# Moving 32 modulation tiles from TensorE to VectorE in a two-layer hybrid backbone

### What is the reference?

```python
for l in range(DEPTH):
    last = l == DEPTH - 1
    mod_x = einsum('bd,de->be', silu(c), w_mod[l]) + b_mod[l]        # w_mod[l]: 1024 x 3072
    shift_x, scale_x, gate_x = split(mod_x, 3)
    mod_c = einsum('d,de->e', silu(c_ctx), w_mod[l]) + b_mod[l]
    shift_c, scale_c, gate_c = split(mod_c, 3)
    hx = rms_norm(x, norm_w[l]) * (1.0 + scale_x) + shift_x
    hc = rms_norm(ctx, norm_w[l]) * (1.0 + scale_c) + shift_c
    px, pc = project(hx, w_in[l]), project(hc, w_in[l])
    attn_x = latent_attention(q_x, k_x, v_x, k_c, v_c, attn_sink[l])
    out_x = mixer_output(px, attn_x, ...)   # gated convolution + attention, sigmoid gates, w_o
    if not last:
        out_c = mixer_output(pc, context_attention(...), ...)
        ctx = ctx + gate_c * out_c
    x = x + gate_x * out_x
return rms_norm(x, final_norm_w)
```

### Which lines change?

The 32 tiles of w_mod that the opening doesn't need (layer 0's gates, layer 1's shifts, scales and gates) are stored transposed, so that a partition holds one output channel and its 1,024 inputs. VectorE multiplies such a tile with a row of silu(c), copied to all 128 partitions, and sums it along the row in the same instruction: two passes a tile (c and c_ctx), one for layer 1's gates, 56 in all. The product goes to PSUM (pS) and is not used. The rows of c and c_ctx come in one load of 1 MB once the convolution's buffers are free, and ScalarE and VectorE make silu of them in five parts. Layer 0's gates and layer 1's shifts and scales (48 passes) stand in the plan behind layer 0's attention, among the slots of gb and wb; layer 1's gates (8 passes) behind layer 1's attention. PSUM's pM then holds only the opening's columns.

```diff
             if layer == 0:
-                firsts = [(0, 2 * KT, KT), (1, 0, PACK), (1, PACK, PACK)]
+                jobs = [("silu", r) for r in range(ROW_PARTS)]
+                for i in range(2 * KT, 3 * KT):
+                    t = self.new_tile("mod", 0, i)
+                    jobs += [("pass", t, 0), ("pass", t, 1)]
+                jobs.append(("gates", 0))
+                for i in range(2 * KT):
+                    t = self.new_tile("mod", 1, i)
+                    jobs += [("pass", t, 0), ("pass", t, 1)]
+                jobs.append(("scales", 1))
             else:
-                firsts = []
+                jobs = [("pass", self.new_tile("mod", 1, i), 0) for i in range(2 * KT, 3 * KT)] + [("gates", 1)]
...
             def modulate(n=1):
...
+                while n > 0 and jobs and convolved and (attended or jobs[0][0] == "silu"):
+                    it.append(jobs.pop(0))
+                    n -= 1
+
+            def among(slots, each=1):
+
+                for n, slot in enumerate(slots):
+                    it.append(slot)
+                    if layer == 0:
+                        modulate(each)
+                if layer:
+                    modulate()
...
                 for kind, j in (("gb", 2 * i), ("gb", 2 * i + 1)):
-                    it += self.tile(kind, layer, j)
-                    modulate(1)
+                    among(self.tile(kind, layer, j), 2)
                 wb = self.tile("wb", layer, i)
...
-                    it += wb
-                if i < KT // 2 - 1:
-                    modulate()
+                    among(wb)
...
             for t in plan.tiles:
+                if t.raw == plan.rows_before:
+                    sp.wait_ge(y_lo, 2 * CT)
+                    sp.dma_start(silu_r[:].rearrange("p s d -> p (s d)"), crow_in).then_inc(crow_got, 16)
                 load(t)
...
+                elif kind == "silu":
+
+                    r = item[1]
+                    row, tanh = row_part(r)
+                    act.wait_ge(crow_got, 16)
+                    wait(act, crow_ready, r - 1)
+                    act.activation(tanh, row, ACT.Tanh, scale=0.5).then_inc(crow_tanh, 1)
...
+                elif kind == "silu":
+
+                    row, tanh = row_part(item[1])
+                    dve.wait_ge(crow_tanh, item[1] + 1)
+                    dve.scalar_tensor_tensor(out=row, in0=tanh, scalar=1.0, in1=row, op0=ALU.add, op1=ALU.mult)\
+                        .then_inc(crow_ready, 1)
+                elif kind == "pass":
+
+                    t, n = item[1:]
+                    wait_raw(dve, t)
+                    dve.wait_ge(crow_ready, ROW_PARTS)
+                    wait(dve, pass_done, plan.pass_at[t, n])
+                    dve.wait_ge(pt_lo, rounds_of(1 if t.layer and t.i >= 2 * KT else 0))
+                    dve.scalar_tensor_tensor(
+                        out=pS[:, 0:D], in0=raw_tile(t), scalar=0.5, in1=silu_r[:, n], op0=ALU.mult, op1=ALU.mult,
+                        accum_out=modv[:, t.layer, t.i, n:n + 1]).then_inc(pass_done, 1)
...
                     pe.wait_ge(sq_added, added_before(0, KT, n))
+                    pe.wait_ge(pass_done, plan.passes_before["scales", 1])
                     pe.wait_ge(pt_lo, next(st for st in plan.steps if st.layer == layer).rounds0)
                     pe.matmul(pS[:, n * BANK:n * BANK + w], ones[:], acc[:, a:a + w],
                               start=True, stop=True).then_inc(sum_done, 1)
```

More of the change, by code:

```diff
@@ L63 @@
 V_SEL = V_EDGE + 4
-PACK = 12
-V_ALL = V_SEL + 2 * PACK
+V_ALL = V_SEL + 4
 RAW = 4
@@ L76 @@
 MID = 5
+ROW_PART = KEYS // 2
+ROW_PARTS = -(-2 * D // ROW_PART)
 class Part:
@@ L117, in __init__ @@
         self.n, self.layer, self.tiles = n, layer, tiles
-        self.rows_after = self.sum_after = 0
-    def early(self):
-        return self.n < KT
+        self.sum_after = 0
 class Step:
@@ L144, in __init__ @@
         self.items, self.tiles, self.pairs, self.steps = [], [], [], []
-        self.mods = self.sums = self.rounds = 0
+        self.mods = self.sums = self.rounds = self.passes = 0
         self.build()
@@ L187, in build @@
         it = self.items
-        due = []
         for layer in range(DEPTH):
@@ L195, in build @@
                 todo += [("ga", 2 * i), ("ga", 2 * i + 1), ("wa", i)]
-            rows = []
             if layer == 0:
-                firsts = [(0, 2 * KT, KT), (1, 0, PACK), (1, PACK, PACK)]
-            else:
-                firsts = []
-            owed = []
+                jobs = [("silu", r) for r in range(ROW_PARTS)]
[7 more added lines that the diff above has]
+                jobs.append(("scales", 1))
+            else:
+                jobs = [("pass", self.new_tile("mod", 1, i), 0) for i in range(2 * KT, 3 * KT)] + [("gates", 1)]
+            convolved, attended = [], []
             begun = []
@@ L216, in fill @@
                         conv.append(slot[1])
+                    if (slot[1].kind, slot[1].i) == ("B", CT - 1) and not begun:
+                        convolved.append(slot[1])
                     n -= 1 if slot[1].kind != "wa" or layer else 0.5
@@ L284, in build @@
                 qs = [queries(pair) for pair in range(3)]
[L285 to L288, removed]
+                it += [wc[0], ("stat", 1, 0), wc[1], wc[2], ("rstd", 1, 0), wc[3], ("own",)]
                 qs.append(queries(3))
@@ L325, in build @@
                         fill(1)
+            attended.append(it[-1])
             while begun or todo:
@@ L346, in build @@
                     modulate()
-            if layer == 0:
-                modulate(sum(size for _, _, size in firsts) + len(rows))
+            modulate(len(jobs))
         it.append(("final",))
@@ L353, in number @@
         slots = ring = ropes = rotated = stacks = splits = tanhs = 0
-        self.mods_before = {}
+        self.mods_before, self.passes_before, self.pass_at = {}, {}, {}
         self.th_tiles = []
@@ L361, in number @@
                 t.begins = t.ends = n
-                if item[2] == 0:
-                    item[1].rows_after = len(self.mods_before)
             if item[0] == "modsum":
                 item[1].sum_after, self.sums = len(self.mods_before), self.sums + 1
-            if item[0] in ("modk", "modv"):
+            if item[0] == "modk":
                 self.mods_before[item] = self.sums
+            if item[0] == "pass":
+                t = item[1]
+                if t.begins is None:
+                    t.begins = n
+                self.pass_at[t, item[2]] = self.passes
+                t.ends, self.passes = n, self.passes + 1
+                t.mod = self.passes
+            if item[0] in ("gates", "scales"):
+                self.passes_before[item] = self.passes
             if item[0] == "slot":
@@ L401, in number @@
         at = {("row", item[1].n) if item[0] == "row" else item: n for n, item in enumerate(self.items)
-              if item[0] == "norm0" or item[0] == "row" and item[1].early() and item[2]}
+              if item[0] == "norm0" or item[0] == "row" and item[2]}
         opening = [(at["row", j], at["row", j]) for j in range(WS)] + [(at["row", KT - 1], at["norm0", KT - 2])]
@@ L416, in number @@
             t.raw = n
-        self.tables_after = max(t.raw for pair in self.pairs if pair.early() for t in pair.tiles)
-        early = {t.raw for pair in self.pairs if pair.early() for t in pair.tiles}
+        early = {t.raw for pair in self.pairs for t in pair.tiles}
+        self.tables_after = max(early)
         last_split = [[t for t in self.split if t.ws() == w][-1] for w in range(WS)]
@@ L444, in number @@
             before.append(t)
+        last_b = max(n for n, item in enumerate(self.items) if item[0] == "slot" and item[1].kind == "B"
+                     and item[1].layer == 0)
+        self.rows_before = next(t.raw for t in self.tiles if self.raw_before[t.raw]
+                                and (self.raw_before[t.raw].begins if self.raw_before[t.raw].split
+                                     else self.raw_before[t.raw].ends) > last_b)
         self.mid_last = [users[n][-1] for n in range(RAW + MORE + EARLY, RAW + MORE + EARLY + MID)]
@@ L472, in v_blocks, with build @@
     return list(range(KEYS // BLK)) if layer == 0 else [1, 2, 3, CTX_BLK, CTX_BLK + 1]
-def build(nc, plan, xs_in, xo_in, vec_in, cos_in, sin_in, mask_in, wt, out):
+def build(nc, plan, xs_in, xo_in, vec_in, cos_in, sin_in, mask_in, crow_in, wt, out):
     stack = ExitStack()
@@ L530, in build @@
                   [("cb", [P, STORE + 2], F32), ("cu", [P, STORE + 2], F32), ("cv", [P, STORE], F32),
-                   ("th", [P, STORE], F32)])
+                   ("th", [P, STORE], F32)],
+                  [("acc__", [P, KEYS], F32), ("silu_r", [P, 2, D], F32)])
+        silu_r = z4["silu_r"]
         yS, xs, yf, h_own, x_own = (z1[n] for n in ("yS", "xs", "yf", "h_own", "x_own"))
@@ L557, in build @@
         slot_read = sems("slot_read", BANKS + 2)
```

(62 more changed lines are left out.)

### What did one profiled run look like?

One profiled execution on the slowest core, in us unless ns is written; L12 is line 12 of the kernel. 1 busy time (PEld: TensorE's weight loads), 2 busy tenths in 40 slices (PEclk: granted clock), 3 DMA queues, 4 the chain that ended last, 5 costly groups with the idle time before them and its releaser, 6 DMA issues.

```text
span 722.1 us, 15299 instructions; the slowest of 8 cores (708.9 to 722.1 us)
## 1 busy us (share of the span) xinstructions
PE 677.4 (94%) x5336; PEld 653.2 (90%) x5336; DVE 390.3 (54%) x879; ACT 263.2 (36%) x565; POOL 26.3 (4%) x21
## 2 busy tenths in 40 slices
PE   2799999999999999999999999998999798999995
PEld 1589999998999999999999989998998797999995
DVE  1577776477575776476446223416437765555313
ACT  3436534335243443353324111234335433233112
POOL 0000000000000000000000000000055200000000
PEclk9899999999999999999999879987989887999987
DMA  8992213121223111411335952341554507666741
GB/s 220 336 313 101 89 59 117 46 102 61 78 96 118 59 59 62 145 59 63 114 117 157 309 204 83 106 166 59 195 183 147 162 20 243 201 225 202 215 168 30
DMA packets 27770, 99.12 MB, mean 137 GB/s; under 512 B 2992, under 2 KB 4656, under 8 KB 27568
## 3 DMA queue, kind: packets, MB, share of 16 engines
q1 hardware_dynamic: 27552, 95.51, 39.8%
q10 hardware_dynamic: 144, 2.63, 1.1%
HBM read 97.61 MB, written 0.52 MB: 136 GB/s over the span
## 4 chain that ended last, share of the span: by engine, by line
PE 79%; DVE 8%; issue 6%; ACT 2%; DMA 2%; SPq 1%; DVEq 1%; POOL 0%; ACTq 0%; POOLq 0%
PE pp L1529 17%; PE pp L1531 16%; PE pp L1530 16%; PE pp L1539 13%; PE pS L1666 3%; PE pM L1567 2%; DMA raw<-wt 2%; PE pS L1652 2%; PE pp L1677 2%; PE pS L1653 2%; PE pp L1678 1%; PE pp L1610 1%; DVE mx L1420 1%; PE pp L1612 1%; PE pp L1611 1%
## 5 line engine op out<-in xcount | busy, mean ns | idle before, releaser
L1529 PE MATMUL pp<-hS,ws 128*128 128x256 f32 (+2 forms) x768 | 245.3, 319 | 3.6 <-DVE hS L724 1.9
L1531 PE MATMUL pp<-hS,ws 128*128 128x256 f32 (+2 forms) x768 | 241.8, 315 | 0.0
L1530 PE MATMUL pp<-hS,ws 128*128 128x256 f32 (+2 forms) x768 | 241.5, 315 | 0.0
L1529 PEld LDWEIGHTS pp<-hS,ws 128*128 128x128 f32 x768 | 149.4, 195 | 7.8 <-issue 7.7
L1530 PEld LDWEIGHTS pp<-hS,ws 128*128 128x128 f32 x768 | 150.0, 195 | 0.2 <-issue 0.2
L1531 PEld LDWEIGHTS pp<-hS,ws 128*128 128x128 f32 x768 | 149.8, 195 | 0.0
L854 ACT ACTIVATE ws<-raw 128x1024 fp32r<-128x1024 f32 x49 | 51.7, 1056 | 29.2 <-PE pp L1531 23.8
L1149 DVE TENSOR_TENSOR ws<-raw,ws 128x1024 fp32r<-128x1024 f32 x45 | 54.8, 1220 | 12.5 <-ACT ws L854 12.4
L1010 ACT ACTIVATE tg<-pp 128x384 f32<-128x384 f32 (+2 forms) x48 | 18.3, 384 | 104.0 <-PE pp L1531 78.9
L1446 DVE TENSOR_TENSOR pt<-pS,pt 128x512 fp32r<-128x512 f32 (+1 forms) x56 | 31.4, 608 | 18.4 <-ACT pt L1067 18.3
L1539 PE MATMUL pp<-h_own,raw 128*128 128x128 f32 (+1 forms) x272 | 37.8, 305 | 3.5 <-DVE th L1340 3.5
(11 more groups left out here) (202 smaller groups left out, 1063.2 us busy)
## 6 DMA issues: line engine op xcount, KB each, us to landing
raw<-wt SPq DMA_DIRECT2D x102, 512.0 KB, 4.9
mid<-wt SPq DMA_DIRECT2D x33, 512.0 KB, 6.0
more<-wt SPq DMA_DIRECT2D x29, 512.0 KB, 4.9
early<-wt SPq DMA_DIRECT2D x8, 512.0 KB, 19.5
xs<-xs_in SPq DMA_DIRECT2D x4, 642.0 KB, 10.1
x<-xs_in ACTq DMA_DIRECT2D x1, 2568.0 KB, 16.5
xo<-xo_in SPq DMA_DIRECT2D x4, 254.0 KB, 10.8
out<-h_own SPq DMA_DIRECT2D x2, 256.0 KB, 2.5
```

The lines of the kernel that those rows point to most:

```text
L1529: pe.matmul(o, hi, a[:, 0, k, c], start=first, stop=False)
L1530: pe.matmul(o, hi, a[:, 1, k, c], start=False, stop=False)
L1531: last = pe.matmul(o, lo, a[:, 0, k, c], start=False, stop=end)
```

### How fast was the old version?

| | us |
|---|---|
| median of 2 runs | 723.45 (722.24 to 724.65) |
| profiled execution, time | 723.64 |
| profiled execution, span of its slowest core (core 2) | 722.1 |
| spans of the 8 cores | 708.9 to 722.1 |
| TensorE matmul busy, core 2 | 677.4 (94%) |
| VectorE busy | 390.3 (54%) |
| ScalarE busy | 263.2 (36%) |
| granted TensorE clock, die 0 and die 1 | 0.952 and 0.967 |

### What was expected?

VectorE was to replace TensorE as the bound in gb and wb. About 4 us gained before 390 us, 2 lost there, 3.6 gained in wo, 0.5 gained, 0.5 lost in layer 1: 5.6 us off, 718 us, range 706 to 735.

### Did it help?

New time over old: 0.9883, so faster.

The changed kernel takes 714.28 us (median of 11 runs, 711.85 to 742.4) against 722.32 us (median of 10 runs) on the same chips; the ratio is 0.9883, 95% interval 0.9861 to 0.9904. That is 8.5 us off (0.0117 x 722.32), with an interval of 6.9 to 10.0 us. The forecast was 718 us, 5.6 us off. In three of the 11 runs one die got a lower clock than the other (716.29 to 742.4 us), and the ratio leaves them out.

What follows compares the result with a forecast made beforehand.

Steps and rivals of the forecast that it cites:

- The row matmuls are worth about 19 us, mostly on the path: Row matmuls leaving TensorE: 8.00 us between 90 and 390 us, 11.18 us between 390 and 525 us, mostly on the path.
- The 2 us that I took off as filling gaps: Before 390 us: of the 8 us of row matmuls, 2 us only fill gaps and bring no gain.
- The rows of c cost about 2 us: Before 390 us: 2 us go to the wait for the 1 MB of c behind the convolution.
- A pass takes 1.35 us: Each VectorE pass over 128x1024, with running sum and wait for the pass before: 1.35 us, 65 us for 48.
- VectorE becomes the bound of the gb and wb stage, which then takes 94 us instead of 84: Gb and wb: VectorE has 97 us of work, TensorE without rows about 84 us; 94 us charged, 2 more than before.
- 97 us of VectorE's work: VectorE before the last wb tile ends: 48 passes, 12 weight halves, yS split, wb's gating and 2 us, together 97 us.
- hide a little: Gb and wb: four banks and three weight buffers hide a little of VectorE's 97 us, so 94 us is charged.
- 2 us lost in gb and wb, 3.6 us gained in wo: Gb and wb take 94 us, 2 more than before; the wo stage gains 3.6 us.
- Layer 1: 0.5 us for eight passes: Layer 1: eight passes between short slots lose 0.5 us.
- The mod arithmetic before layer 1 shrinks: Mod arithmetic before layer 1, 548.1 to 548.7 us, becomes shorter by about 0.5 us.
- The strongest way to the other side: Passes of 1.6 us or more, c's load stalling 8 us: about 738 us; slower by over 2% had chance 0.15.

### Why was the prediction right, and where its terms were off?

It said faster by 5.6 us, 718 us, range 706 to 735 us; measured were 714.28 us and 8.5 us off. The main cause of the outcome: the row matmuls, 19 us of records, left TensorE, which set the pace, and 6.7 us came back because VectorE gets to the end of the gb and wb stage late. TensorE then waits for it for 4.9 to 6.3 us, and on some cores its clock stays at the lower level for longer behind that wait. On one chip at a clock of 1.00 in the gb and wb stage, gb, wb and wo (with wc and layer 1's first norm) together took 136.1 us with the passes cut to 32 columns, 142.8 us with whole passes, and 149.0 us in the kernel before. When the row matmuls of 16 tiles (10.3 us) were put back on TensorE beside the passes, the waits for VectorE were gone and the kernel stood at 0.999 of the kernel before (0.9975 to 1.0004): the gain hangs on TensorE's time.

- *The row matmuls are worth about 19 us, mostly on the path: right.* Up to the end of the convolution about 3.4 us went, in the attention stage 4.3 us (118.4 to the 114.1 us that were measured without the wait for c), in the gb, wb and wo stages 12.9 us (149.0 to 136.1 us, with narrow passes): 20.6 us, put together from executions on three chips. The 2 us that I took off as filling gaps were not there. The row matmuls' own records sum to 18.3 us in the same stages of the kernel before; in gb and wb 9.2 us went for 5.6 us of them, and 1.4 us more was TensorE's wait for ScalarE's copy of the rows, which I had not counted. The rest of that difference was not taken apart.
- *The rows of c cost about 2 us: right.* ScalarE waited 3.9 to 6.1 us for the load and TensorE 0.8 to 3.0 us behind it. With the silu items one place later the stage took 114.1 us on all cores, against 115.3 to 117.9 us.
- *A pass takes 1.35 us: right in the mean.* It is 1.23 us and 0.14 us for the read. From its start to the next operation it takes 1.47 us where another pass follows, since each waits for the one before, and about 1.14 us where something else does; for the 44 passes before VectorE's split of m, wo's input, that is 1.3 us each.
- *VectorE becomes the bound of the gb and wb stage, which then takes 94 us instead of 84: the mechanism was right, the term was mis-sized, and so was its place.* I charged 10 us and it cost 6.7 us. I put 97 us of VectorE's work in front of the split of m; it got there 85.4 us after the stage began, because 4 of the 48 passes run in the wo stage, where VectorE has room, and because 44 passes at 1.3 us and 11 weight halves, each followed by the next operation after 1.14 us, come to less than 65 and 15 us. The stage itself took 84.7 us at full clock, 1.5 us more than with narrow passes. The buffers that I said "hide a little" hid most of the lag until the gating of the last wb tile (VectorE's product of its output and the gate), and there TensorE waited 4.9 us in two waits that are absent with narrow passes. Nothing in the sum stood for TensorE's clock behind such a wait: it was 0.91 in the wo stage on two of four cores, and 0.97 with narrow passes.
- *2 us lost in gb and wb, 3.6 us gained in wo: both missed.* The 92 us that I took for gb and wb before is right for a clock of 1.00 (92.4 us); on the core that I read it was 98.4 us at 0.90. At 1.00 the stage gained 7.7 us (92.4 to 84.7), and the wo stage lost 1.4 us (56.7 to 58.1). Together they gained 6.2 us where I had 1.6 us.
- *Layer 1: 0.5 us for eight passes. Mis-sized and wrongly explained.* The last stage became 2.2 us longer in the profiled executions, and 1.3 to 2.1 us on two cores at one clock level (48.3 and 49.1 against 47.0 us at 0.81). With narrow passes it was still 48.1 and 48.2 us, so most of it isn't VectorE's time. On that chip TensorE waited there for weight loads, for 0.9 to 4.3 us on all eight cores of the changed kernel and for 0.8 to 2.3 us on six of the narrow one, and on no core of the kernel before. The eight tiles of layer 1's gates are now loaded in this stage: in the first pair of profiled executions core 2 moved 11.54 MB of weights from 650 to 700 us, against 8.39 MB from 660 to 715 us before, and a load into the same buffers took 9.8 us to land instead of 4.8 us. That these loads are the cause fits the traces, but no run took them away.
- *The mod arithmetic before layer 1 shrinks:* not seen apart from the rest; it lies within the stages above.

The sum with measured terms: -3.6 (to the convolution's end) - 2.5 (attention) - 6.2 (gb, wb, wo; 149.0 to 142.8 us), all three the means of cores 0 to 3 on the third chip, + 1.3 (tail, core 7) = -11.0 us. Measured were 8.5 us, on another chip and on whichever core is slowest; the 2.5 us between them were not traced to a stage. That the forecast of 5.6 us came within 2.9 us of the measured gain is in part luck: its gain up to the end of attention was 2.1 us too small (4 against 6.1) and that of gb, wb and wo 4.6 us, and only the tail (1.3 us) went the other way.

The strongest way to the other side, passes of 1.6 us or more and a stall of 8 us for c, didn't happen: a pass took 1.47 us with its wait, and c held ScalarE for 6.1 us at most and TensorE for 3.0 us.

What stays open is the clock. In the first profiled executions the mean granted clock of the gb and wb stage was 0.95 before (0.90 to 1.00 by core) and 0.86 after (0.81 to 0.90), with windows at 0.81, between TensorE's two levels of 1.2 and 2.4 GHz. On two other chips every kernel that was profiled had 1.00 there, the changed one with TensorE busy for 83.4 and VectorE for 78.6 of 84.2 us. So neither VectorE's work nor the denser matmuls lowered the clock there; whether they did on the first chip no run shows. It mattered less than it seems: at 0.86 the gb and wb stage took 90.9 us instead of 84.7, but the next took 54.3 us instead of 58.1, as a slower TensorE leaves VectorE time to catch up: on none of its eight cores did TensorE wait for the gating of the last wb tile. Gb, wb and wo together gained 7.4 us in that pair of executions and 6.2 us on the chip that granted 1.00 in gb and wb.

The Trainium skill, in "TensorE: Matmul & The Clock Gate", section "Seeing it yourself", describes a limiter that takes a whole die to 13/16 of the clock (0.81) once three of its cores run dense matmuls. The level of 0.81 is in this case's windows; that it follows from dense matmuls on all cores is not, as the changed kernel's eight cores had 0.99 to 1.00 from 60 to 385 us, with TensorE busy for 317 to 320 of these 325 us.

### What carries over to other kernels?

Moving work from the engine that sets the pace to one with room pays by the time it takes there (here 19 us), less the lag of the second engine at the next place where the two wait for each other, and less what TensorE's clock does behind such a wait. Read that lag by summing the second engine's work up to that place, not over the span, and ask which of the moved items can stand behind it: the four passes that ran in the wo stage were covered, the run of passes right before the m split was not. An item that waits for a load in the queues of two engines should stand where the load has landed: one place later was enough to end a wait of up to 6.1 us.

### What did the runs show of the hardware that was not expected?

- A wait of TensorE costs more than itself. On core 0 of the changed kernel it stood still for 4.3 us ahead of wo, and the granted clock was 0.50 (1.2 GHz) while it went on from 476 to 481 us, and 0.57 from 484 to 488 us. With narrow passes one such fall of about 3.3 us made the wo stage 52.9 us instead of the 51.3 us of the core that had none.
- TensorE's slower clock can leave the time of two stages nearly as it is: 145.2 us for gb, wb and wo at a mean clock of 0.86 in the first of them, 142.8 us at 1.00, as VectorE's lag and TensorE's slowness overlap.
- The granted clock differs by chip and by stage: in gb and wb the changed kernel had 0.81 to 0.90 on one chip and 1.00 on another; in layer 1's stage the changed kernels had 0.94 to 0.97 on the second chip, and the narrow one and the kernel before 0.81 to 0.84 on the third, where the unaltered changed kernel had 0.94 to 0.96 on six cores. The kernel before took 722.32, 709.96 and 726.68 us in the three calls.
- Reading out a sum along the row cost VectorE the same at both lengths that were run: 0.14 us behind 1,024 columns and 0.14 us behind 32, whose product took 0.19 us.
